# Second gate's projection moved behind the expert rows, and a shorter way from the merge to the first expert indices

### What does this kernel compute?

```python
mod = silu(c) @ w_ada + b_ada                       # w_ada: 1024 x 6144
sh_m, sc_m, gt_m, sh_f, sc_f, gt_f = split(mod, 6)
h    = modulate(rmsnorm(x, g_mix_pre), sh_m, sc_m)  # h * (1 + scale) + shift
proj = h @ w_in
...                                                 # attention over 768 keys, pooling mixer, gates
y     = (gates_a * attn_out + gates_b * y_pool) @ w_out
x_mid = x + gt_m * rmsnorm(y, g_mix_post)

hf = modulate(rmsnorm(x_mid, g_ffn_pre), sh_f, sc_f)
q = (hf @ peer_wq).reshape(n_tok, 8, 2, 128)        # 8 heads, two halves
s = einsum('thpc,pnc->thpn', q, peer_keys)          # 128 keys for each half
s_top, i_top = top_k(s, 16)
cand     = s_top[..., 0, :, None] + s_top[..., 1, None, :]       # 16 x 16 sums
cand_idx = i_top[..., 0, :, None] * 128 + i_top[..., 1, None, :]
best, pos = top_k(cand.reshape(n_tok, 8, 256), 16)
experts = take_along_axis(cand_idx.reshape(n_tok, 8, 256), pos)  # 16 of 16384, 8 heads
g = softmax(best)
a = gelu(einsum('thkd,td->thk', peer_u[experts], hf)) * g
out = x_mid + gt_f * rmsnorm(einsum('thk,thkd->td', a, peer_v[experts]), g_ffn_post)
```

### What was edited?

1. The last four `ada_rows` chunks leave the stream and VectorE. The second gate's 4 MB are laid out as weights for TensorE instead: three chunks of 1 MB (`ada_gate`, 128 output columns of each half) and two of 0.5 MB (`ada_gate_end`, 64 columns of each half). SyncE issues them once the slot `SLOTS - 4` has landed. TensorE multiplies them with `silu(c)`, copied over 64 token columns by GpSimd, and adds to a bias row that a small matmul has put into PSUM. `g_ffn_post` comes as a row by another small matmul. VectorE multiplies gain, norm and the matmul's output in two parts (448 and 64 columns), each stored by a DMA of its own.
2. The pieces of the last two slots go: all 64 slots are fetched whole, and the output's sum of squares is one activation.
3. `mod_rows(10)` and `mod_rows(11)` move ahead of `x_mid`, and several products with vectors move ahead of the norms that they used to follow.
4. TensorE gets 12 and 10 filler matmuls (`keep_warm`) around the norm of `x_mid`, and starts `wq` on the first of the two copies of `hf`.
5. The first eight expert indices of the first head group come from the 8 x 8 sums of the eight best of each half (`first_eight`) and are written before the rest of that routing.

```diff
--- before.py
+++ after.py
 _ORDER = ("ada_mix*6 ada_rows ada_mix*2 ada_rows*2 w_lora ada_rows w_gate*2 uq*2 w_gate uk w_gate ada_rows w_gate*2 ada_rows "
-          "w_gate*2 ada_rows w_poolx*4 uv w_pool ada_rows w_out*2 ada_rows w_out*2 ada_rows*3 wq*8 "
-          "ada_rows*4")
+          "w_gate*2 ada_rows w_poolx*4 uv w_pool ada_rows w_out*2 ada_rows w_out*2 ada_rows*3 wq*8")
...
-AT_ONCE = SLOTS - 6
-LAST = 2
-WARM = {s: 4 for s in range(SLOTS - 9, SLOTS - 4)} | {SLOTS - 4: 3, SLOTS - 3: 3}
+AT_ONCE = SLOTS - 5
+BEHIND = SLOTS - 4
+GATES = 3
+ENDS = 2
+GATE_W = 2 * P
+END_W = GATE_W // ENDS
+FRONT = D // 2 - END_W // 2
...
-            for n in range(2):
-                w = slice(n * D // 4, (n + 1) * D // 4)
+            sp.wait_ge(rows_in[BEHIND % RING], 16 * (BEHIND // RING + 1))
+            for n in range(GATES):
+                wait_free(sp, NCH + SLOTS + n)
+                sp.dma_start(ring[(NCH + SLOTS + n) % RING][:, :], a["ada_gate"][n]).then_inc(gate_in[n], 16)
+            wait_free(sp, NCH + SLOTS + GATES)
+            for n in range(ENDS):
+                w = slice(n * KC * END_W, (n + 1) * KC * END_W)
+                sp.dma_start(ring[(NCH + SLOTS + GATES) % RING][:, w], a["ada_gate_end"][n]).then_inc(gate_in[GATES + n], 16)
+            for n, w in ((0, slice(0, FRONT)), (1, slice(FRONT, D // 2))):
                 sp.wait_ge(out_ready, n + 1)
                 sp.dma_start(out[:, w], x_mid_tok[:, w]).then_inc(out_stored, 16)
             sp.wait_ge(out_stored, 32)
...
@@ -474,37 +483,13 @@
                 at = NCH + s
                 if s == SLOTS // 2:
 
-                    pool.wait_ge(gcol_ready, 1)
+                    g.tensor_copy(silu_gate[:, :, :], silu[:, :, 0:1].to_broadcast([P, KC, OWN])).then_inc(silu_gate_ready, 1)
                 if s % 8 == 0:
                     pool.wait_ge(idx_ready, s // 8 + 1)
                 wait_free(pool, at)
-                if s >= SLOTS - LAST:
-                    continue
                 g.indirect_dma_start(out=ring[at % RING][:, :], out_offset=None, in_=a["experts"],
                                      in_offset=bass.IndirectOffsetOnAxis(ap=idx[:, s:s + 1], axis=0),
                                      ).then_inc(rows_in[s % RING], 16)
...
+            act.dma_start(late_rows[0:2, :], a["late_rows"]).then_inc(late_in, 16)
...
-            for side, done, n in ((0, acc_left, 1), (1, v_used, SLOTS)):
-                act.wait_ge(done, n)
-                w = slice(side * D // 4, (side + 1) * D // 4)
-                f(y_sq.rearrange("p k t -> p (k t)")[:, w], bank(2 + side, D // 4), ACT.Square,
-                  accum_out=o_ss[:, side:side + 1]).then_inc(o_sq_ready, 1)
+            act.wait_ge(v_used, SLOTS)
+            f(y_sq.rearrange("p k t -> p (k t)"), bank(2), ACT.Square, accum_out=o_ss[:, :]).then_inc(o_sq_ready, 1)
             act.wait_ge(o_sum_done, 1)
             f(o_std[:, :], bank(6, 1), ACT.Sqrt, scale=1.0 / D, bias=col("eps")).then_inc(o_std_ready, 1)
...
@@ -849,59 +832,80 @@
             mod_rows(7)
             mod_rows(8)
             mod_rows(9)
+            mod_rows(10)
+            mod_rows(11)
+            dve.wait_ge(y_sq_ready, 1)
+            step.link(v.tensor_tensor(y_n[:, :, :], tiles(5), per_feature(gcol_mix[:, :]), ALU.mult))
             dve.wait_ge(y_std_ready, 1)
             step.link(v.reciprocal(tok_rs[:, :], tok_std[:, :]))
-            step.link(v.tensor_tensor(y_n[:, :, :], tiles(5), per_token(tok_rs[:, :]), ALU.mult))
-            step.link(v.tensor_tensor(y_n[:, :, :], y_n[:, :, :], per_feature(gcol_mix[:, :]), ALU.mult))
+            step.link(v.tensor_tensor(y_n[:, :, :], y_n[:, :, :], per_token(tok_rs[:, :]), ALU.mult))
             v.tensor_tensor(x_mid[:, :, :], x_own[:, :, :], y_n[:, :, :], ALU.add).then_inc(x_mid_ready, 1)
-            dve.wait_ge(xm_sq_ready, 1)
-            v.tensor_reduce(xm_part[:, :], y_sq.rearrange("p k t -> p t k"), AX.X, ALU.add).then_inc(xm_part_ready, 1)
-            for i in range(10, 12):
-                mod_rows(i)
-            dve.wait_ge(xm_std_ready, 1)
-            step.link(v.reciprocal(tok_rs[:, :], tok_std[:, :]))
-            step.link(v.tensor_tensor(y_n[:, :, :], x_mid[:, :, :], per_token(tok_rs[:, :]), ALU.mult))
             sh_f = mod_vector(1)
             sc_f = mod_vector(2)
             step.link(v.scalar_tensor_tensor(out=a_ffn[:, :], in0=sc_f, scalar=1.0, in1=colv("g_ffn_pre"),
                                              op0=ALU.add, op1=ALU.mult))
-            step.link(v.tensor_tensor(y_n[:, :, :], y_n[:, :, :], per_feature(a_ffn[:, :]), ALU.mult))
+            dve.wait_ge(xm_sq_ready, 1)
+            v.tensor_reduce(xm_part[:, :], y_sq.rearrange("p k t -> p t k"), AX.X, ALU.add).then_inc(xm_part_ready, 1)
+            dve.wait_ge(x_mid_ready, 1)
+            step.link(v.tensor_tensor(y_n[:, :, :], x_mid[:, :, :], per_feature(a_ffn[:, :]), ALU.mult))
+            dve.wait_ge(xm_std_ready, 1)
+            step.link(v.reciprocal(tok_rs[:, :], tok_std[:, :]))
+            step.link(v.tensor_tensor(y_n[:, :, :], y_n[:, :, :], per_token(tok_rs[:, :]), ALU.mult))
             for twin in range(2):
                 v.tensor_tensor(hfd[:, :, twin, :], y_n[:, :, :], per_feature(sh_f), ALU.add).then_inc(hf_ready, 1)
 
             dve.wait_ge(rows_copied, 1)
             dve.wait_ge(fold_ready, 2)
 
-            def expert_ids(hg, first):
+            def expert_ids(hg, first, n=TOPK):
 
                 at = slice(first, first + 8)
-                step.add(v.tensor_scalar(pos_half[:, 0, at], pos[:, at], 4, None, ALU.logical_shift_right))
-                step.add(v.tensor_scalar(pos_half[:, 1, at], pos[:, at], TOPK - 1, None, ALU.bitwise_and))
+                step.add(v.tensor_scalar(pos_half[:, 0, at], pos[:, at], n.bit_length() - 1, None, ALU.logical_shift_right))
...
+                step.link(v.tensor_reduce(sel[:, :, at], pick[:, :, at, 0:n], AX.X, ALU.add))
                 ids = slice(hg * TOPK + first, hg * TOPK + first + 8)
                 v.scalar_tensor_tensor(out=idx[:, ids], in0=sel[:, 0, at], scalar=float(NK),
                                        in1=sel[:, 1, at], op0=ALU.mult, op1=ALU.add).then_inc(idx_ready, 1)
 
-            def route(hg):
-
-                dve.wait_ge(sc_copied, hg + 1)
-                sc = s_sb[hg]
+            def first_eight():
+
+                dve.wait_ge(sc_copied, 1)
+                sc = s_sb[0]
                 for p in range(2):
                     step.add(v.max(top[:, p, 0:8], sc[:, p, :]))
                 step.sync()
+                step.add(v.tensor_tensor(cand8[:, :, :], top[:, 0, 0:8].unsqueeze(2).to_broadcast([P, 8, 8]),
+                                         top[:, 1, 0:8].unsqueeze(1).to_broadcast([P, 8, 8]), ALU.add))
+                for p in range(2):
+                    step.add(v.max_index(top_i[:, p, 0:8], top[:, p, 0:8], sc[:, p, :]))
+                step.sync()
+                cf = cand8.rearrange("p x y -> p (x y)")
+                step.link(v.max(best[:, 0:8], cf))
+                step.link(v.max_index(pos[:, 0:8], best[:, 0:8], cf))
+                expert_ids(0, 0, 8)
+
+            def route(hg):
+
+                dve.wait_ge(sc_copied, hg + 1)
+                sc = s_sb[hg]
+                if hg:
+                    for p in range(2):
+                        step.add(v.max(top[:, p, 0:8], sc[:, p, :]))
+                    step.sync()
                 for p in range(2):
                     step.add(v.match_replace(s_work[:, p, :], top[:, p, 0:8], sc[:, p, :], LOWEST))
-                for p in range(2):
-                    step.add(v.max_index(top_i[:, p, 0:8], top[:, p, 0:8], sc[:, p, :]))
+                if hg:
+                    for p in range(2):
+                        step.add(v.max_index(top_i[:, p, 0:8], top[:, p, 0:8], sc[:, p, :]))
...
                     step.add(v.max(top[:, p, 8:16], s_work[:, p, :]))
@@ -914,9 +918,11 @@
                 cf = cand.rearrange("p x y -> p (x y)")
                 step.link(v.max(best[:, 0:8], cf))
                 step.add(v.match_replace(cand_work[:, :], best[:, 0:8], cf, LOWEST))
-                step.add(v.max_index(pos[:, 0:8], best[:, 0:8], cf))
+                if hg:
+                    step.add(v.max_index(pos[:, 0:8], best[:, 0:8], cf))
                 step.sync()
-                expert_ids(hg, 0)
+                if hg:
+                    expert_ids(hg, 0)
                 step.link(v.max(best[:, 8:16], cand_work[:, :]))
...
                 v.tensor_tensor(gate[:, hg, :], best[:, :], best[:, 0:1].to_broadcast([P, TOPK]),
@@ -945,46 +951,29 @@
             for s in range(SLOTS):
                 if s in ROUTE_BEFORE:
                     hg = ROUTE_BEFORE.index(s)
+                    if hg == 0:
+                        first_eight()
                     route(hg)
                     if hg == 0:
 
-                        for i in range(12, 16):
-                            mod_rows(i)
```

(120 more changed lines are left out.)

54 lines of the change are left out of this document (13 added, 41 removed).

### Where does the old version spend its time?

One profiled execution on the slowest core, in us unless ns is written; L12 is line 12 of the kernel. 1 busy time (PEld: TensorE's weight loads), 2 busy tenths in 40 slices (PEclk: granted clock), 3 DMA queues, 4 the chain that ended last, 5 costly groups with the idle time before them and its releaser, 6 DMA issues.

```text
span 393.8 us, 5107 instructions; the slowest of 8 cores (390.3 to 393.8 us)
## 1 busy us (share of the span) xinstructions
PE 252.2 (64%) x2008; PEld 164.4 (42%) x2008; DVE 221.7 (56%) x549; ACT 71.4 (18%) x181; POOL 97.2 (25%) x90
## 2 busy tenths in 40 slices
PE   2977888588898750797044564555634566666994
PEld 2655677355668640685022221221212222222762
DVE  0335378635731538186599558954579544444455
ACT  3313133022401020022222001200012000000103
POOL 0000004930010000017321632254321443333400
PEclk9999899699999895699565855676565855555799
DMA  7999999999999999999999999999999999999991
GB/s 195 333 304 340 338 328 334 330 335 342 335 331 335 335 335 331 343 330 340 339 328 343 331 340 335 335 340 334 333 320 337 336 331 337 330 341 321 335 309 65
DMA packets 18652, 127.13 MB, mean 323 GB/s; under 512 B 2098, under 2 KB 2610, under 8 KB 4292
## 3 DMA queue, kind: packets, MB, share of 16 engines
q0 software_dynamic: 9520, 67.11, 50.2%
q1 hardware_dynamic: 8784, 59.25, 45.2%
q10 hardware_dynamic: 324, 0.44, 0.6%
HBM read 126.53 MB, written 0.26 MB: 322 GB/s over the span
## 4 chain that ended last, share of the span: by engine, by line
DMA 67%; PE 14%; DVE 13%; issue 3%; ACT 1%; SPq 1%; DVEq 0%
DMA ring<-in_experts,idx 39%; DMA ring<-in_ada_rows 17%; DMA ring<-in_w_out 6%; DMA ring<-in_ada_mix 5%; PE ps L1098 4%; PE ps L1282 3%; DVE ring L705 2%; PE ps L995 2%; PE ps L1176 1%; DVE ring L935 1%; PE ps L1145 1%; PE ps L1189 1%; PE ps L1181 1%; DVE krd L786 1%; ACT prob L591 1%
## 5 line engine op out<-in xcount | busy, mean ns | idle before, releaser
L1282 PE MATMUL ps<-ring,diag 128*64 128x256 f32 x512 | 102.2, 550 | 90.2 <-DVE diag L943 90.2
L935 DVE SCALAR_TENSOR_TENSOR ring<-ring,hf_tok 128x1024 f32<-128x1024 f32 x64 | 78.3, 1225 | 67.4 <-DMA ring<-in_experts,idx 67.2
L485 POOL DMA_INDIRECT ring<-in_experts,idx x62 | 68.5, 1105 | 172.7 <-PE ps L1282 98.8
L1282 PEld LDWEIGHTS ps<-ring,diag 128*64 128x64 f32 x512 | 44.7, 190 | 144.4 <-DVE diag L943 122.2
L705 DVE SCALAR_TENSOR_TENSOR ring<-ring,silu_row 128x1024 f32<-128x1024 f32 x32 | 37.8, 1222 | 18.5 <-DMA ring<-in_ada_rows 18.5
L649 ACT ACTIVATE gel<-dot 128x1 f32<-128x1 f32 x64 | 13.0, 203 | 153.6 <-DVE ring L935 153.6
L1098 PE MATMUL ps<-ring,hfd 128*64 128x128 f32 x256 | 17.5, 304 | 8.0 <-DVE hfd L870 8.0
L943 DVE TENSOR_SCALAR diag<-fold,gel,gate 128x64 f32<-128x64 f32 x64 | 21.4, 334 | 0.9 <-ACT gel L649 0.8
L1098 PEld LDWEIGHTS ps<-ring,hfd 128*64 128x64 f32 x256 | 16.6, 156 | 8.5 <-issue 8.3
L1041 PE MATMUL ps<-w_kva,x_t 128*128 128x192 f32 x96 | 18.7, 347 | 1.4 <-DVE w_kva L724 1.4
L1041 PEld LDWEIGHTS ps<-w_kva,x_t 128*128 128x128 f32 x96 | 16.5, 201 | 4.0 <-issue 2.8
(11 more groups left out here) (223 smaller groups left out, 329.2 us busy)
## 6 DMA issues: line engine op xcount, KB each, us to landing
ring<-in_ada_rows SPq DMA_DIRECT2D x16, 1024.0 KB, 28.7
ring<-in_ada_mix SPq DMA_DIRECT2D x8, 1024.0 KB, 24.6
ring<-in_w_gate SPq DMA_DIRECT2D x8, 1024.0 KB, 29.5
ring<-in_wq SPq DMA_DIRECT2D x8, 1024.0 KB, 28.4
ring<-in_w_poolx SPq DMA_DIRECT2D x4, 1024.0 KB, 25.4
ring<-in_w_out SPq DMA_DIRECT2D x4, 1024.0 KB, 21.3
x_t<-in_x_t SPq DMA_DIRECT2D x4, 768.0 KB, 20.0
ring<-in_uq SPq DMA_DIRECT2D x2, 768.0 KB, 33.2
```

The source lines that it names most:

```text
L485: g.indirect_dma_start(out=ring[at % RING][:, :], out_offset=None, in_=a["experts"], in_offset=bass.IndirectOffsetOnAxis(ap=idx[:, s:s + 1 ...
L935: v.scalar_tensor_tensor(out=u, in0=u, scalar=1.0, in1=hf_tok[:, :], op0=ALU.mult, op1=ALU.mult, accum_out=dot[:, s:s + 1]).then_inc(dot_r ...
L1282: ins = mm(ps[half * OWN:(half + 1) * OWN, 2 + side, 0:D // 4], diag[s % 4][:, :], rows[:, at:at + D // 4], start=(s == 0), stop=(s == SLO ...
```

### How fast was the old version?

| | before |
|---|---|
| median of 3 runs | 397.16 us (396.82 to 405.39) |
| the profiled execution | 395.55 us, span of its slowest core 393.8 us |
| spans of the 8 cores | 390.3 to 393.8 us |
| busy: TensorE, VectorE, ScalarE, GpSimd | 64%, 56%, 18%, 25% |
| DMA: moved, mean rate | 127.13 MB, 323 GB/s |
| DMA in the 40 slices of the page | 0.7 in the first, 0.9 or more in 38, 0.1 in the last |
| DMA rate in the slices between 40 and 370 us | 320 to 343 GB/s |
| chain that ended last, by engine | DMA 67%, TensorE 14%, VectorE 13% |

### Faster or slower?

New time over old: 1.0085, so slower.

The changed kernel takes 400.62 us in the median of 6 runs (399.45 to 401.15); the kernel before took 396.99 us in 6 runs on the same chip. The ratio is 1.0085, 95% interval 1.0059 to 1.0110: slower by 3.6 us where 3.3 us less were forecast. The profiled execution took 400.71 us, with a span of 399.0 us on its slowest core, core 6 (393.9 to 399.0 us over the cores).

What follows compares the result with a forecast made beforehand. The prediction took DMA to bound the kernel nearly throughout. A tail shorter by 4.8 us, less a gap of 1.5 us, made it 3.3 us faster, 397.2 to 393.8 us, range 389.5 to 397.3.

Steps and rivals of the forecast that it cites:

- What bounds it: Whole kernel: DMA bounds it nearly throughout and the bytes stay, so only the tail and any gap in the middle count.
- The first fetch at about 171: Between `wq` and the experts: first fetch issued at about 171 instead of 175.3, 3.3 us of it from 8 by 8 sums.
- The hole of 1.5 us: Between the last `wq` chunk and the first expert bytes: DMA gap of 0 to 3 us, taken as 1.5.
- when the queue runs dry: Behind `wq`: `ada_rows` 9 lands at 143.3, ten chunks of 3.1 us later, near 174.5, the queue is dry.
- the start: At the first expert fetch: first bytes come some 2 us after its issue at about 171.
- The tail of 4.5 us instead of 9.3: Behind the last transfer: narrow matmuls 1.0, VectorE operations and hand-overs 0.9, store 2.6; 4.5 us, saving 4.8.
- The way to the other side that was named: Moved row dots delay `x_mid`, first fetch at 176 or later, gap of 4 to 5 us, slower end fetches: 398 us.

### Why was the prediction wrong?

The cause of the outcome is that the change opened a hole in the DMA stream and gave nothing back at the end. The hole: in the kernel before, the DMA engines lost nothing between 162 and 190 us; in the changed kernel they lost 3.4 us in the median over the cores (1.3 to 5.6), and 4.7 on the slowest. So the transfers ended 2.6 us later in the median and 4.5 us later on the slowest core (388.8 against 384.3). The end: the time from the end of the transfers to the end of the kernel, the tail, was 9.0 us before and 9.2 after, in the median. The kernel's time rose by 3.6 us (396.99 to 400.62 us).

The forecast was 3.3 us less, so it was off by 6.9 us. It had the tail shorter by 4.8 us, where it grew by 0.2, and the hole at 1.5 us instead of 3.4: 5.0 and 1.9 us. That these add up to the whole is in part chance, since the tail is a median over cores and the time is that of the slowest.

**What bounds it: right as far as it goes.** The forecast said that the DMA engines bound the kernel, so that only a hole in the middle and the tail count. With the shorter way to the first fetch put into the kernel before, where 4 MB are still queued between `wq` and the experts, nothing was lost in the middle and the time did not move (ratio to the kernel before 0.9982, 0.9955 to 1.0010). Against the transfers of that kernel, those of the five others on the same chip ended later by about what more they lost in the middle: 3.1 us for 3.3, 6.9 for 6.9, 3.0 for 3.3, 3.7 for 3.9 and 0.7 for 0.4. The 6.9 us are those of the gate sent last with the old, longer way to the first fetch, which lost 7.2 us and had a ratio of 1.0176 (1.0098 to 1.0254). So the shorter way saves the transfers nearly 4 us or nothing, by what is queued in front of it.

**The first fetch at about 171: right.** It was issued at 171.1 instead of 175.3 on the slowest core; the sums of 8 by 8 gave 3.1 us and the faster `wq` the rest. On the other cores it came up to 2.9 us earlier still, or 0.5 later (168.2 to 171.6).

**The hole of 1.5 us: mis-sized, by three terms.** The first is when the queue runs dry. The forecast let it be near 174.5, at the landing of an earlier chunk plus ten chunks of 3.1 us. But on the slowest core the DMA share began to fall at 170 (0.60, then 0.45, 0.12, 0.06 in steps of 1 us). A landing is not a place in the stream: from the landing of that chunk at 142.4 to 174 the core moved 9.6 MB, while the ten chunks behind it are 10.5 MB, so 0.9 MB of them, 2.7 us at 336 GB/s, had been moved before it was reported as landed. That fits what the Trainium skill says in DMA: Bandwidth & Descriptors, section Why a DMA increments its semaphore by 16 and not by 1: a transfer is spread over up to 16 DMA engines that finish independently, and it counts as landed with the last of them; counting from landings thus puts the dry moment too late, as here. The second term is the start: from the issue at 171.1 to a share of 0.73 passed 2.9 us, and to a full share 3.9 us, where 2 were assumed. The third was put at nothing: once the share was full again the rate stayed low, 293 GB/s from 176 to 186 us in the median over the cores against 333 in the kernel before, which costs 1.2 us. Why it is low behind the hole is not shown.

That the hole comes from the missing bytes was shown by filling it. In a kernel with the gate asked for later and no fillers between its products, 1 MB of the gate was fetched behind `wq` again: the loss fell from 4.2 to 0.7 us, the transfers ended 3.0 us earlier, and the time fell by 2.0 us (393.37 to 391.34 us).

**The tail of 4.5 us instead of 9.3: wrong.** This is the step that failed most. It assumed that the expert work and most gate products hide under the gate's transfers, so that one product of 0.5 MB, two small VectorE operations and the store stand behind the last landing. The tail measured 9.2 us. Three things stood against the step.

First, the gate's chunks, asked for when slot 60 had landed, shared the DMA engines with the last slots: slots 62 and 63 came 5.4 and 5.9 us behind the one before them instead of some 3.1, and the last dot began at 384.5, 4.3 us ahead of the end of the transfers. The Trainium skill has the rule in DMA: Bandwidth & Descriptors, section SWDGE vs HWDGE vs iDMA: a DMA engine goes round-robin between its queues, those of GpSimd and of SyncE being different ones. The trace agrees: with both queues filled, a slot took nearly twice as long. With the gate asked for two slots later the last four slots came 3.0 to 3.4 us apart again.

Second, TensorE works in the order of its program. One gate product stood in front of the last expert product and four behind it, with three groups of fillers of 0.86 us behind it as well. From the last expert product on it ran 9.8 us without a pause, and the transfers were over for nearly 8 us of that. The forecast priced the products of the last chunk and not the queue in front of them, nor the fillers, which were in the diff. Without the late fillers the tail fell to 6.3 us, 2.9 less than in the changed kernel and 2.3 less than in a kernel of the same chip that has them. On the slowest core part of the gain went again, since its last expert product and the gate product behind it took 1.7 us more at a granted clock of 0.54 to 0.60; in time (ratio 1.0056, 1.0023 to 1.0090) this alone is not told apart from the changed kernel's 1.0085.

Third, even with the gate asked for later and no fillers between its products, the tail was 6.6 us and not 4.5. On the slowest core TensorE then waited for a 1 MB chunk until 385.4, and the two half chunks behind it had landed by the time that its product was done, so that 3.0 us of products and 1.7 us of VectorE work stood one behind the other after the last long wait (1.0 and 0.9 in the forecast), ahead of the store. That kernel took 1.0031 (1.0004 to 1.0057) times the time of before. Of the kernels with the gate last, only the one with this end and a chunk back in the middle was level with before (0.9988, 0.9962 to 1.0014), and none was faster.

**The way to the other side that was named**, 398 us, came near the outcome by a wrong cause: it had moved row dots delay the first fetch to 176 or later, and a gap of 4 to 5 us from that. The fetch was early, as forecast, and still too late for a stream that had nothing left.

What is open: the ratios of the experiments and that of the changed kernel are from two chips, and the changed kernel was not run on the second. Why the cores differ in when they issue the first fetch, and so in what they lose, was not looked into. The last two slots, fetched whole instead of in pieces, were not put back by themselves, so their part in the tail is not known.

### What carries over to other kernels?

Bytes moved away from in front of a dependent chain leave a hole where they stood, unless the chain's first request goes out before the last queued byte is moved, by as much as a first request needs until the engines are full (2.9 to 3.9 us here). Keep enough queued in front of the chain and move only the rest: here one chunk of the four took the loss from 4.2 to 0.7 us in the median, with 3.3 us left on one core; two were not tried. Find the dry moment from bytes moved or the DMA share and not from landings. And before work is counted as hidden behind the last transfers, list the in-order queue of the engine that must do it from the last arrival on, fillers included, and ask which arrivals the moved transfers will slow.

### What did the runs show of the hardware?

A stream of indirect fetches that starts on idle DMA engines took 2.9 us from the first issue to a share of 0.73 and 3.9 us to full, on the slowest core of the changed kernel. Behind it the rate stayed low at a full share for about 10 us: 295 GB/s from 175 to 185 us at a share of 1.00, and 283 to 309 over the eight cores from 176 to 186, against 324 to 350 in the slices of the steady stretch behind it.

Two queues that were both filled split the engines about evenly at the end of the kernel: the last two 1 MB slots came 4.5 to 6.8 us apart over the eight cores, where slots fetched alone came 3.0 to 3.3 us apart on the slowest.

A group of three filler matmuls took 0.86 us at the full clock and 1.58 us at the lower one. Where expert and gate products were queued behind such groups, taking three of them out shortened the tail by 2.3 to 2.9 us.
